# A hybrid SSM / RG-LRU block on eight cores: resident weights loaded in float32 and converted on VectorE and ScalarE

## The edit

The five resident blocks are now loaded as float32, in ten halves of 128 x 2048 elements, by SyncE's queue into five staging buffers (three in regA, two in gen) and converted to bf16 by VectorE (halves 0, 2, 4, 6, 8) and ScalarE (halves 1, 3, 5, 7, 9). A buffer's next load waits for the cast of its last content. TensorE waits for both casts of a block. GpSimd starts its first eight conversions only when the last half has landed. The order of the steps of the first tile and of the prefix tiles on TensorE, ScalarE and VectorE is changed too.

```diff
+STAGED = [(g, h) for g in RESIDENT for h in range(2)]
+STAGE_OF = [3, 4, 0, 1, 2, 3, 4, 0, 1, 2]
...
+    stage = [regA[:, 4096 * k:4096 * (k + 1)].bitcast(F32).rearrange("p (c t) -> p c t", t=512) for k in range(3)]
+    stage += [gen[:, 4 * k:4 * k + 4, :] for k in range(2)]
...
         def kept(*g):
-            pe.wait_ge(*on("w_res", *g))
+            pe.wait_ge(*on("w_cv", *g, 0))
+            pe.wait_ge(*on("w_cv", *g, 1))
             return resident[g]
...
         for j in range(NJ):
             norm_T(1, 0, j, 4 + j)
+        xb_kept(0, 0)
         xb_kept(0, 1)
+        dt_in(0, 2)
         xb_kept(0, 2)
-        dt_in(0, 2)
-        xb_kept(0, 0)
         decays(0, 3)
+        xb_kept(0, 3)
         xb_kept(0, 5)
         xb_kept(0, 4)
-        xb_kept(0, 3)
         lx_kept(0, 0)
+        ri(0, 1)
         ri(0, 0)
-        ri(0, 1)
...
+        def weight_cast(n):
+            g, h = STAGED[n]
+            act.wait_ge(*on("w_ld", n))
+            ACT(resident[g][:, 4 * h:4 * h + 4, :], stage[STAGE_OF[n]], AF.Copy).then_inc(*up("a_wcv", "w_cv", *g, h))
...
         for j in range(NJ):
             norm_out(1, 0, j)
+        weight_cast(1)
+        weight_cast(3)
         act.wait_ge(*on("cst"))
+        xb_in(0, 1)
+        xb_in(0, 0)
+        dt_out(0)
         xb_in(0, 2)
-        dt_out(0)
-        xb_in(0, 1)
         xb_out(0, 1)
-        xb_in(0, 0)
-        xb_out(0, 2)
-        xb_in(0, 5)
         decays_out(0)
-        xb_in(0, 4)
+        weight_cast(5)
         xb_out(0, 0)
         xb_in(0, 3)
+        xb_out(0, 2)
+        xb_in(0, 4)
+        weight_cast(7)
+        xb_in(0, 5)
         xb_out(0, 4)
+        lx_in(0, 0)
         xb_out(0, 3)
+        weight_cast(9)
+        lx_cast(0, 0)
         xb_out(0, 5)
-        lx_in(0, 0)
-        lx_cast(0, 0)
         lru_gates(0, 0)
...
+        def weight_cast(n):
+            g, h = STAGED[n]
+            dve.wait_ge(*on("w_ld", n))
+            dve.do.tensor_copy(out=resident[g][:, 4 * h:4 * h + 4, :], in_=stage[STAGE_OF[n]]).then_inc(*up("v_wcv", "w_cv", *g, h))
...
         for j in range(NJ):
             norm_h(1, 0, j)
+        weight_cast(0)
         dt_bias(0)
+        weight_cast(2)
+        xb_conv(0, 0)
         dt_a(0)
         xb_conv(0, 2)
-        xb_conv(0, 0)
+        weight_cast(4)
+        weight_cast(6)
+        xb_conv(0, 3)
+        xb_conv(0, 4)
         xb_conv(0, 5)
-        xb_conv(0, 4)
-        xb_conv(0, 3)
+        weight_cast(8)
         decays(0)
...
         pool.do.dma_start(out=wdt[:, :, :], in_=w_view[:, :, 2560:2576]).then_inc(*up("d_wdt", "wdt", by=16))
-        for i, g in enumerate(RESIDENT):
-            name, rb, c0, m, off = GROUPS[g][0]
-            pool.do.dma_start(out=resident[g][:, :, :], in_=w_view[:, :, c0:c0 + m]).then_inc(*up(f"d_res{i}", "w_res", *g, by=16))
...
         before_s(0)
         before_l(0)
+        pool.wait_ge(*on("w_ld", len(STAGED) - 1))
         convert(8)
...
         sp.do.dma_start(out=rowb[:, 0:R_PN1], in_=d_rowb[:, 0:R_PN1]).then_inc(*up("d_const", "const", by=16))
-        sp.do.dma_start(out=bdf, in_=d_bd).then_inc(*up("d_bd", "bd_in", by=16))
-        sp.wait_ge(*on("w_res", "lx", 0))
+        w_view = dram["w_in"].rearrange("(kc p) c -> p kc c", p=128)
+        last = {}
+        for n, (g, h) in enumerate(STAGED):
+            k = STAGE_OF[n]
+            if k in last:
+                sp.wait_ge(*on("w_cv", *last[k]))
+            c0 = GROUPS[g][0][2]
+            sp.do.dma_start(out=stage[k], in_=w_view[:, 4 * h:4 * h + 4, c0:c0 + 512]).then_inc(*up(f"d_stg{k}", "w_ld", n, by=16))
+            last[k] = (*g, h)
+            if n == 1:
+                sp.do.dma_start(out=bdf, in_=d_bd).then_inc(*up("d_bd", "bd_in", by=16))
```

In `prefix_tile` and `halo_tile`, the steps of tiles 0 to 3, the lists of TensorE, ScalarE and VectorE hold the same steps in another order. An excerpt, VectorE's list of an S tile:

```diff
-            xs_decay(ti, 2)
             xs_decay(ti, 0)
-            xs_decay(ti, 1)
-            lru_ix(ti, 0)
             b_out(ti)
             xs_decay(ti, 3)
-            norm_h(1, nx, 1)
+            lru_ix(ti, 0)
+            xs_decay(ti, 2)
+            xs_decay(ti, 1)
             lx_conv(ti, 1)
             norm_h(1, nx, 0)
+            norm_h(1, nx, 1)
...
```

More of the change, by code:

```diff
@@ L106 @@
         "g_const", "g_norm", "g_in", "g_lru", "g_ssd", "g_mix", "g_ffn",
-        "d_const", "d_rows", "d_bd", "d_wdt", "d_xh", "d_diag"]
+        "a_wcv", "v_wcv", "d_const", "d_rows", "d_bd", "d_wdt", "d_xh", "d_diag"]
 SEMS += [f"d_x{j}" for j in range(NJ)] + [f"d_s{j}" for j in range(NJ)] + [f"d_o{j}" for j in range(NJ)]
-SEMS += [f"d_slot{i}" for i in range(NSLOT)] + [f"d_res{i}" for i in range(len(RESIDENT))] + [f"d_cv{g}" for g in range(len(GROUPS))]
+SEMS += [f"d_slot{i}" for i in range(NSLOT)] + [f"d_stg{i}" for i in range(5)] + [f"d_cv{g}" for g in range(len(GROUPS))]
 def build_program():
@@ L669, in prefix_tile @@
                 return
+            to_tokens(ti, 1, 5)
+            to_tokens(ti, 0, 4)
+            b_tokens(ti, 7)
             to_tokens(ti, 2, 6)
-            b_tokens(ti, 7)
-            to_tokens(ti, 0, 4)
-            to_tokens(ti, 1, 5)
+            to_tokens(ti, 3, 4)
             lx_kept(ti, 1)
-            to_tokens(ti, 3, 4)
             norm_T(1, nx, 1, 5)
+            norm_T(1, nx, 0, 4)
             ri(ti, 2)
-            norm_T(1, nx, 0, 4)
             norm_T(1, nx, 3, 7)
-            ri(ti, 3)
             norm_T(1, nx, 2, 6)
             state_in(ti, 0)
-            dt_in(nx, 2)
-            xb_kept(nx, 1)
+            ri(ti, 3)
             xb_kept(nx, 0)
             lx_kept(ti, 2)
-            xb_kept(nx, 3)
+            xb_kept(nx, 1)
             xb_kept(nx, 2)
+            dt_in(nx, 2)
             ri(ti, 4)
             ri(ti, 5)
+            xb_kept(nx, 3)
+            lx_kept(ti, 3)
             decays(nx, 3)
-            lx_kept(ti, 3)
             xb_kept(nx, 5)
@@ L703, in halo_tile @@
             to_tokens(ti, 3, 4)
-            sums(ti, 2)
-            b_tokens(ti, 7)
             to_tokens(ti, 2, 6)
             lx_kept(ti, 1)
+            to_tokens(ti, 1, 5)
+            sums(ti, 2)
             to_tokens(ti, 0, 4)
-            to_tokens(ti, 1, 5)
             norm_T(1, nx, 1, 5)
@@ L712, in halo_tile @@
             ri(ti, 2)
+            norm_T(1, nx, 2, 6)
+            b_tokens(ti, 7)
             ri(ti, 3)
-            norm_T(1, nx, 2, 6)
+            norm_T(1, nx, 3, 7)
             state_in(ti, 0)
-            norm_T(1, nx, 3, 7)
+            front(ti, 3)
             lx_kept(ti, 2)
-            front(ti, 3)
             y_off(ti, 3)
+            y_diag(ti, 3)
             dt_in(nx, 2)
-            ri(ti, 5)
-            ri(ti, 4)
-            y_diag(ti, 3)
             state_in(ti, 1)
@@ L726, in halo_tile @@
             xb_kept(nx, 0)
+            ri(ti, 4)
+            ri(ti, 5)
             lx_kept(ti, 3)
@@ L729, in halo_tile @@
             xb_kept(nx, 2)
+            xb_kept(nx, 5)
             ri(ti, 6)
             ri(ti, 7)
-            xb_kept(nx, 5)
+            xb_kept(nx, 4)
             sums(nx, 2)
             decays(nx, 3)
-            xb_kept(nx, 4)
         def up_column(ti, c, gw, vw, a=None):
@@ L1269, in prefix_tile @@
             norm_in(1, nx, 3)
+            lx_in(ti, 1)
             norm_in(1, nx, 1)
             norm_r(1, nx, range(NJ))
-            lx_in(ti, 1)
+            lx_cast(ti, 1)
             lru_exps(ti, 0)
-            lx_cast(ti, 1)
+            norm_out(1, nx, 0)
             norm_out(1, nx, 1)
+            norm_out(1, nx, 2)
+            norm_out(1, nx, 3)
             lru_gates(ti, 1)
[L1277 to L1281, removed]
             xb_in(nx, 0)
             lx_in(ti, 2)
+            xb_in(nx, 1)
+            lru_exps(ti, 1)
+            lx_cast(ti, 2)
+            xb_in(nx, 2)
             dt_out(nx)
+            lru_gates(ti, 2)
+            xb_out(nx, 0)
+            xb_in(nx, 3)
+            lru_exps(ti, 2)
             if MODES[nx] == "H":
                 dt_log(nx)
[L1287 to L1293, removed]
             decays_out(nx)
@@ L1298, in prefix_tile @@
             lx_cast(ti, 3)
+            xb_out(nx, 1)
+            lru_gates(ti, 3)
             xb_in(nx, 4)
-            lru_gates(ti, 3)
             lru_exps(ti, 3)
@@ L1310, in halo_tile @@
             nx = ti + 1
-            xs_out(ti, 3)
             norm_in(1, nx, 2)
             norm_in(1, nx, 0)
+            lx_in(ti, 1)
             norm_in(1, nx, 3)
-            lx_in(ti, 1)
+            xs_out(ti, 3)
             norm_in(1, nx, 1)
             norm_r(1, nx, range(NJ))
+            lx_cast(ti, 1)
             lru_exps(ti, 0)
             norm_out(1, nx, 1)
-            lx_cast(ti, 1)
             norm_out(1, nx, 0)
@@ L1324, in halo_tile @@
             norm_out(1, nx, 3)
+            state_out(ti, 0)
+            seg_exps(ti, 3)
             lx_in(ti, 2)
-            seg_exps(ti, 3)
-            state_out(ti, 0)
+            lru_exps(ti, 1)
+            xb_in(nx, 1)
+            dt_out(nx)
             lx_cast(ti, 2)
-            dt_out(nx)
-            lru_exps(ti, 1)
```

(104 more changed lines are left out.)

## The computation

```python
h = rmsnorm(x, mix_pre_norm)                       # x: (4, 4096, 1024) float32
u_z, u_xbc, u_dt, u_ly, u_lx, u_g = split(h @ w_in)  # 1024 | 1536 | 16 | 1024 | 1024 | 2048
xbc = silu(causal_dwconv(u_xbc, conv_w, conv_b))   # 4 taps
y_a = gated_rmsnorm(ssd_chunked(xbc, softplus(u_dt + dt_bias)), silu(u_z))
xc  = causal_dwconv(u_lx, lru_conv_w, lru_conv_b)  # 4 taps
y_b = rg_lru_scan(xc) * gelu(u_ly)                 # block-diagonal gates wr, wi on xc
m   = sigmoid(g_a) * (y_a @ P_a) + sigmoid(g_b) * (y_b @ P_b)
x   = x + rmsnorm(m @ W_out, mix_post_norm)
h   = rmsnorm(x, ffn_pre_norm)
x   = x + rmsnorm(geglu(causal_dwconv(h @ W_up)) @ W_down, ffn_post_norm)
```

## Where the time went without the edit

| what | before |
|---|---|
| time, median of 3 | 1710.93 us (1710.81 to 1714.06) |
| profiled execution, its own time | 1707.01 us |
| its span on the slowest core | 1705.5 us (cores 1697.4 to 1705.5) |
| TensorE busy | 1464.5 us, 86% |
| VectorE busy | 1220.0 us, 72% |
| ScalarE busy | 1117.7 us, 66% |
| GpSimd busy | 200.9 us, 12% |
| GpSimd's DMA queue (software) | 47,984 packets, 39.10 MB, 21.9% of 16 engines' span |
| SyncE's and the other hardware queues | 31,828 packets, 194.56 MB, 33.4% |

### Profiler output for the unedited kernel

The page is one execution under the profiler, slowest core; times in us unless marked ns, Lnnn a source line. Parts: engine busy times, 40 slices in busy tenths (PEclk is TensorE's granted clock), DMA queues, the critical chain, the costliest instruction groups (busy, mean ns, idle before and its releaser), DMA issues.

```text
span 1705.5 us, 26622 instructions; the slowest of 8 cores (1697.4 to 1705.5 us)
## 1 busy us (share of the span) xinstructions
PE 1464.5 (86%) x8850; PEld 774.0 (45%) x8850; DVE 1220.0 (72%) x1766; ACT 1117.7 (66%) x1988; POOL 200.9 (12%) x258
## 2 busy tenths in 40 slices
PE   3685949479889798999799999988999999799998
PEld 1342424234445477544445444444554444446443
DVE  1889898997695567466966875589578566975862
ACT  3689897987893565448945764599267447954652
POOL 6003110100000023100000340000023200000340
PEclk9878888798999999999999999999999999999999
DMA  9999999999425324244254333422643334243442
GB/s 182 153 232 124 140 112 136 106 126 174 120 75 180 117 100 144 105 173 149 72 174 151 148 148 124 173 99 100 207 155 123 141 141 149 74 160 137 148 149 99
DMA packets 79947, 235.36 MB, mean 138 GB/s; under 512 B 5442, under 2 KB 51778, under 8 KB 60484
## 3 DMA queue, kind: packets, MB, share of 16 engines
q1 hardware_dynamic: 31828, 194.56, 33.4%
q0 software_dynamic: 47984, 39.10, 21.9%
HBM read 259.10 MB, written 47.19 MB: 180 GB/s over the span
## 4 chain that ended last, share of the span: by engine, by line
PE 60%; ACT 14%; DVE 12%; issue 11%; DMA 2%; POOL 1%; DVEq 0%; ACTq 0%; POOLq 0%
PE ps_pair L402 36%; PE ps_pair L822 7%; ACT s_gen L1020 5%; DVE s_gen L1608 4%; PE ps_pair L647 3%; PE ps_pair L761 3%; PE ps_pair L500 3%; ACT L1020 2%; DMA s_slot<-w_in 2%; ACT s_regA L1020 2%; ACT s_ya_tok L1020 2%; DVE s_h_tok L1608 1%; PE ps_pair L837 1%; DVE s_ybuf L1605 1%; DVE s_gen L1750 1%
## 5 line engine op out<-in xcount | busy, mean ns | idle before, releaser
L1608 DVE SCALAR_TENSOR_TENSOR s_gen<-ps_pair,s_cvec,s_gen 128x510 f32<-128x510 f32 (+3 forms) x690 | 465.5, 741 | 97.0 <-ACT s_edge L1020 91.3
L402 PE MATMUL ps_pair<-s_regB,s_slot 128*128 128x512 bf16 (+2 forms) x1968 | 411.4, 366 | 22.7 <-DVE s_gen L1608 8.8
L402 PE MATMUL ps_pair<-s_hT,s_slot 128*128 128x512 bf16 (+2 forms) x1552 | 331.9, 368 | 23.4 <-DVE s_gen L1608 5.4
L1020 ACT ACTIVATE s_gen<-ps_pair,s_cvec 128x512 f32<-128x512 f32 x294 | 212.0, 772 | 200.1 <-PE ps_pair L402 155.0
L402 PEld LDWEIGHTS ps_pair<-s_regB,s_slot 128*128 128x128 bf16 x1968 | 189.6, 98 | 227.9 <-issue 29.9
L402 PEld LDWEIGHTS ps_pair<-s_hT,s_slot 128*128 128x128 bf16 x1552 | 147.8, 98 | 188.8 <-issue 36.6
L2257 POOL TENSOR_TENSOR s_regA<-s_gen 128x512 bf16<-128x512 f32 x96 | 124.8, 1300 | 733.9 <-ACT s_gen L1020 731.4
L1020 ACT ACT_TABLE_LOAD x109 | 139.8, 1283 | 31.0 <-POOL s_cst L2332 11.7
L822 PE MATMUL ps_pair<-s_slot,s_regA 128*128 128x512 bf16 x672 | 153.7, 389 | 2.9 <-POOL s_regA L2257 2.9
L1020 ACT ACTIVATE s_ya_tok<-ps_pair 128x512 bf16<-128x512 f32 (+2 forms) x49 | 36.5, 744 | 181.3 <-PE ps_pair L647 132.0
L1020 ACT ACTIVATE s_gen<-s_gen 128x512 f32<-128x512 f32 (+1 forms) x144 | 112.5, 781 | 18.3 <-DVE s_gen L1608 13.7
(11 more groups left out here) (222 smaller groups left out, 2148.0 us busy)
## 6 DMA issues: line engine op xcount, KB each, us to landing
s_slot<-wscr SPq DMA_DIRECT2D x145, 1024.0 KB, 6.8
s_x_tok<-x SPq DMA_DIRECT2D x36, 512.0 KB, 10.6
wscr<-w_up POOLq DMA_DIRECT2D x12, 1024.0 KB, 100.9
out<-s_x_tok SPq DMA_DIRECT2D x16, 512.0 KB, 2.8
wscr<-w_down POOLq DMA_DIRECT2D x6, 1024.0 KB, 121.0
s_slot<-w_in POOLq DMA_DIRECT2D x4, 1024.0 KB, 32.2
wscr<-w_in POOLq DMA_DIRECT2D x4, 1024.0 KB, 56.7
wscr<-w_in POOLq DMA_DIRECT2D x8, 512.0 KB, 121.8
```

What stands on the lines that cost most here:

```text
L402: mm = pe.do.matmul(out, w[:, kc, co:co + 128], act_T[:, kc, cs], start=(kc == 0), stop=(kc == 7))
L1020: return act.do.activation(out=out, in_=in_, func=func, **kw)
L1608: return dve.do.scalar_tensor_tensor(out=out, in0=a, scalar=s, in1=b, op0=op0, op1=op1)
```

## Expected

It took the start as bound first by arriving data, then by VectorE and ScalarE. Start -6, casts +3, reordered prefix tiles -2 gave -5 us: 1706 us, range 1697 to 1714.

## Timing with the edit

New time over old: 1.0057, so slower.

| what | before | after |
|---|---|---|
| time, median of 5 | 1710.93 us | 1722.04 us |
| ratio to before, 95% interval | | 1.0057, 1.0040 to 1.0073 |
| profiled execution, span of the slowest core | 1705.5 us | 1720.5 us |
| VectorE, ScalarE busy | 1220.0, 1117.7 us | 1226.6, 1128.6 us |
| first product of 512 columns | 32.0 us | 30.0 us |

The kernel is slower by 11 us. Some executions have two or more cores at a lower granted clock and end later; ratios leave out those that are clearly longer, and where a number holds one with cores at 0.93 to 0.94 instead of 0.95, the text says "lower clock". The last three lines are medians of the eight cores, read from their timelines. The start did come sooner, and by the first square of the next tile (ScalarE's pass over the new x tile) the kernel is 8 us late.

What follows compares the result with a forecast made beforehand.

Steps and rivals of the forecast that it cites:

- The start was to be 6 us sooner: Start of the first tile: norm_h about 6 us earlier, first weight halves at about 26 us, first product at 27: -6 us.
- a rival of x and rowb: Start, DMA engines: with the converting loads gone, the x tiles and rowb lose their rival; part of the -6 us.
- twice the bytes are read: Resident weight loads: twice the bytes are read, but by plain transfers; no separate charge in the sum.
- The casts were charged 3 us: First tile, VectorE and ScalarE: four of ten casts in idle time, three per engine (4.2 and 6.3 us) partly idle: +3 us.
- The reordered lists were counted as -2 us: Prefix tiles: their reordered steps were counted as a gain of 2 us, with little to support it.
- The strongest way to slower: First tile: float32 lands after 75 us, casts block both engines before the convolutions, 8 us late, 1719 us; slower overall 0.17.
- The later conversions were said to end in time: GpSimd's queue: later conversions start some 30 us later and end about as before, far ahead of their use.

## Review

### Why the prediction was wrong

The prediction was 1706 us, 5 us faster; the measured ratio is 1.0057 (1.0040 to 1.0073), 11 us slower. The main cause of the loss is the orders of steps that came with the staged loads, in two places (the old orders fit the staged loads no better, as said below); the casts' engine time has a smaller part, and the bytes none that was found. In the change's first tile TensorE makes the fifth pair of products ahead of the fourth, while ScalarE and VectorE take the fourth first; with these two calls swapped, the first square of the next tile (ScalarE's first pass over its x) came at 79.4 us instead of 83.0 (75.0 before the change). With the swap and with the old lists of the S and H tiles, new loads and all ten casts still in place, the kernel took 1.0018 (0.9998 to 1.0039) times the time of before: between half and two thirds of the loss are gone (4.3 us of 10.8 are left by the medians of the times, 5.1 by the mean span of the cores). What is left was not taken apart further. Ten casts for nothing, with the old loads and the first tile's new lists, cost some 4 us by the time, so the casts can be most of it; the place of dt_a, told below, is the other candidate.

- **The start was to be 6 us sooner, by earlier memsets and by less traffic beside x and rowb; it was 2 us.** This step failed in size, and its reason with it. GpSimd's memsets did end sooner, at 7.2 us instead of 11.6, but ScalarE's first step then waited for the x tile (to 12.66 us on core 1), and its first square stayed at 13.0 us in the median of the cores. The converting loads were taken for a rival of x and rowb on the DMA engines, and it was overlooked that the float32 halves take their place on them: rowb landed at 19.66 us instead of 21.03, and the normalised tile (norm_h) came 1.9 us sooner, not 6. The two halves of the first block landed early enough, but the first product then waited 3.06 us for ScalarE's cast of the second half, behind its evictions. So the new loads gave next to nothing here: with the old loads and only the first tile's new lists, the first product came at 30.5 us and the first convolution at 38.9, in the change at 30.0 and 38.9, and before at 32.0 and 40.9. The 2 us come from beginning with the block that lands first. The Trainium skill says on its page "DMA: Bandwidth & Descriptors", section "Issuing engines are not separate DMA queues", that transfers started by different engines run on the same 16 DMA engines and interleave. By that the trace agrees: from 0 to 20 us the DMA share was 0.90 before and 0.87 after, in the medians of the cores. The prediction also said that twice the bytes are read; both kernels read 259.10 MB from DRAM, as the float32 weights are read either way, and what doubled is what arrives in SBUF (10.49 MB more on the hardware queues, 5.25 MB less on the software queue).
- **The casts were charged 3 us; the cost was about that size.** The charge was three casts on each engine in partly idle time. A half took 1.23 us on VectorE (1.4 estimated) and 1.90 us on ScalarE (2.1). In the change's own order casts 4 and 6 fall into a gap of VectorE, which still waits 3.27 us (core 1) after them; with both on GpSimd the third convolution was no earlier. Cast 8 costs its 1.2 us, between the last convolution and VectorE's cast of bd (the gates' matrix), which the next eviction waits for. ScalarE's cast of half 5 stands ahead of the third pair's eviction: from the start of the decay sums to the third convolution it took 10.1 us on the two cores of the change that were at full clock there, and 8.9 to 9.0 us on the six such cores before, so about 1 us is laid to it. Ten casts for nothing at the same places, with the old loads, moved the first square by 2.0 us and the time by some 4 us.
- **The reordered lists were counted as -2 us, "with little to support it"; this step had the wrong sign.** It rested on nothing but that the order was changed. The new lists of the first tile alone, with old loads and no cast, brought the first square to 83.3 us (+8.3) and the time to ratio 1.0042 (1.0026 to 1.0058); the new lists of the S and H tiles alone cost 1.0050 (1.0031 to 1.0069). Lateness is how much later than in the kernel before the same step comes. In the change it grows by 3.1 us between the first square and the first full tile, and with the old S and H lists that growth is gone (7.9 to 7.7 us), though with these lists alone put back the time stayed at ratio 1.0056 (1.0043 to 1.0069), as 3.8 us were lost further on. In the first tile the trace shows two faults. The swapped pairs make ScalarE wait 4.34 us and VectorE 2.59 us. And dt_a (VectorE's step that the decay sums need) stands behind a convolution, so the decay sums start 1.1 us later than before (43.4 against 42.3 us) although the tile began 2 us sooner; with the new lists and the old loads they start at 43.3 us, so the loads and casts have no part in it. TensorE idles ahead of them, and its third pair of products starts 1.1 us late and ends some 2 us late: on six of eight cores a stretch at half clock now lies between 45 and 53 us, where before two cores had one. That dt_a's place is a fault of its own is read from the trace and was not tested by moving it.
- **The strongest way to slower was named wrongly.** It was that the 10 MB land after 75 us. They had landed by 59.5 us (core 1), when GpSimd's wait for the last half ended. The time it gave, 1719 us, with a first tile 8 us late, is nearly what was measured, but by another cause: that is luck.
- **The later conversions were said to end in time; they did.** GpSimd's first eight conversions were issued at 59.54 us instead of 28 us, the last of all landed at 443.4 us instead of 438.0 (medians), and the full tiles lost nothing: the lateness is 13.2 us at the second full tile and 13.1 at the end.

The lateness in the first tile adds up, in medians of the cores: -2.0 us at the first convolution, +2.5 at the third (the late decay sums, the half clock and cast 5), +5.1 at the fourth (the pairs), +6.4 at the bd cast (cast 8), +7.1 at TensorE's gate products, +8.0 at the first square.

Are the new loads then free? Not with every order. With all of before's lists and only the loads and casts new, the kernel took 1.0074 (1.0055 to 1.0093): the old list makes a pair of the second block first, whose last half was cast at 35.8 us, so that the first convolution is 3.6 us late, and casts 4 and 8 add 1.2 us each in VectorE's chain (late by 4.8, 6.0 and 8.0 us at the second and third convolution and at the bd cast). So the loads want the first block first, as the change has it, and the losses of orders and loads do not add: alone they cost 1.0042, 1.0050 and 1.0074, together 1.0057. The new orders are thus no worse for the staged loads than the old ones; what was shown is that a third order, with the two pairs swapped and the old S and H lists, is better than both.

Open is why 2.1 us more go in the H tile and the first full tile. With the old S and H lists it was 3.8 us, and with the first tile's lists alone 0.3 us; the time at half clock between 330 and 570 us was 27.3 us in the change, 34.1 and 27.3 us in these two and 22.4 us before, so it doesn't follow the loss closely. Which part of the S lists loses, and an order with dt_a ahead of the first convolution, were not tried.

### What to carry to other kernels

On engines that run fixed lists, a change of the load path is a change of arrival order, and the lists have to be made for it: compare, pair by pair, the order in which one engine makes things with that in which the next takes them. Never count a reordering as a gain without tracing one tile through it; such a line in a sum is worth at least its own size in either direction. Before charging a new step on an engine, look whether the engine waits behind it: then the step is free as far as that wait reaches, and moving it elsewhere wins nothing. And when one wait is taken away, look what the same step would wait for next: here the memsets ended 4 us sooner, and the x tile took their place.

### What the runs showed of the hardware

- The cast of 128x2048 from float32 to bf16, both in SBUF, took 1.22 us on VectorE, 1.90 us on ScalarE and 1.89 us on GpSimd (whose times in the profile are rough), which was thus about as fast as ScalarE.
- The clock: on core 0 TensorE had been busy 3.89 of 6 us ahead of a stretch that was granted 0.66, with the first tile's new lists alone; before, busy 5.95 of 6 us, it was granted 1.00. The same eight small matmuls of the decay sums took 1.04 us at full clock (2.4 GHz) and 1.87 us at half (1.2 GHz). The Trainium skill's page "TensorE: Matmul & The Clock Gate", section "What's actually happening", says that the gate follows how busy the array has recently been; the trace agrees in the count of cores: with the wait all eight had the stretch, without it two. It is no certainty, as two cores of the change waited and had none there. What a stretch cost: in the kernel before, it took 8.9 to 9.0 us from the start of the decay sums to the third convolution on the six cores at full clock, and 10.6 us on the two with a stretch at half clock.
- A converting load into bf16 took about 40 us of the 16 DMA engines for five blocks of 2 MB of float32, the plain float32 loads of the same blocks about 36 us (medians of the cores, four kernels with each).
